# Step-size product, exit statistics, filler matmuls and the first weight split of a two-layer decoder trunk

**Profiler page.** The page is one execution under the profiler, slowest core; times in us unless marked ns, Lnnn a source line. Parts: engine busy times, 40 slices in busy tenths (PEclk is TensorE's granted clock), DMA queues, the critical chain, the costliest instruction groups (busy, mean ns, idle before and its releaser), DMA issues. The chain is left out here.

```text
span 1798.9 us, 31687 instructions
## 1 busy us (share of the span) xinstructions
PE 1713.7 (95%) x13660; PEld 1624.1 (90%) x13660; DVE 1028.6 (57%) x1233; ACT 785.5 (44%) x938; POOL 264.2 (15%) x151
## 2 busy tenths in 40 slices
PE   6999999999999989999999999999999999999998
PEld 6999988988886889999989999888888869899997
DVE  5545346777787554444354443658596874645433
ACT  5444244323366445443354432444334753544423
POOL 0111000032225001120011110000404240012100
PEclk8999999999999999999999999999999999999999
DMA  4444443544455435444434444344545363344442
GB/s 139 153 159 144 147 137 94 160 147 124 136 152 152 146 95 163 140 159 145 143 116 144 159 140 155 106 123 148 158 119 161 121 187 118 113 145 145 158 141 76
DMA packets 237478, 250.30 MB, mean 139 GB/s; under 512 B 6920, under 2 KB 221648, under 8 KB 237382
## 3 DMA queue, kind: packets, MB, share of 16 engines
q1 hardware_dynamic: 199264, 230.18, 40.3%
q10 hardware_dynamic: 38118, 18.72, 3.7%
HBM read 228.36 MB, written 20.52 MB: 138 GB/s over the span
## 5 line engine op out<-in xcount | busy, mean ns | idle before, releaser
L1079 DVE TENSOR_TENSOR WL<-RAW,WH 128x2048 fp32r<-128x2048 f32 x200 | 467.0, 2335 | 429.0 <-ACT WH L679 428.7
L1574 PE MATMUL PS<-XH,WH 128*128 128x320 f32 x2144 | 682.2, 318 | 5.0 <-ACT KF L813 2.3
L1576 PE MATMUL PS<-XH,WL 128*128 128x320 f32 x2144 | 665.6, 310 | 0.0
L1575 PE MATMUL PS<-XL,WH 128*128 128x320 f32 x2144 | 665.5, 310 | 0.0
L679 ACT ACTIVATE WH<-RAW 128x2048 fp32r<-128x2048 f32 x200 | 382.6, 1913 | 552.6 <-PE PS L1576 552.3
L1574 PEld LDWEIGHTS PS<-XH,WH 128*128 128x128 f32 x2144 | 405.5, 189 | 27.3 <-issue 16.3
L1575 PEld LDWEIGHTS PS<-XL,WH 128*128 128x128 f32 x2144 | 405.6, 189 | 3.4 <-issue 1.2
L1576 PEld LDWEIGHTS PS<-XH,WL 128*128 128x128 f32 x2144 | 405.3, 189 | 0.0
L1574 PE MATMUL PS<-HH,WH 128*128 (+1 forms) x1056 | 335.1, 317 | 5.0 <-ACT SQS L1029 3.6
L1575 PE MATMUL PS<-HL,WH 128*128 (+1 forms) x1056 | 329.5, 312 | 0.0
L1576 PE MATMUL PS<-HH,WL 128*128 (+1 forms) x1056 | 329.5, 312 | 0.0
(11 more groups left out here) (289 smaller groups left out, 1517.0 us busy)
## 6 DMA issues: line engine op xcount, KB each, us to landing
RAW<-w_in SPq DMA_DIRECT2D x52, 1024.0 KB, 5.3
RAW<-ffn_w_gate SPq DMA_DIRECT2D x44, 1024.0 KB, 5.3
RAW<-ffn_w_up SPq DMA_DIRECT2D x44, 1024.0 KB, 5.3
RAW<-ffn_w_down SPq DMA_DIRECT2D x44, 1024.0 KB, 4.9
RAW<-w_out SPq DMA_DIRECT2D x16, 1024.0 KB, 4.9
SIN<-state_ssm SPq DMA_DIRECT2D x16, 512.0 KB, 4.3
ssm_sample<-SIN SPq DMA_DIRECT2D x16, 512.0 KB, 4.9
SIN<-state_hgrn ACTq DMA_DIRECT2D x12, 512.0 KB, 4.3
```

The costliest lines, as they stand in the source:

```text
L1079: V.tensor_tensor(WL[:, slot, :], RAW[:, slot, :], WH[:, slot, :].bitcast(F32), ALU.subtract).then_inc(lo_ready.sem, 1)
L1574: pe.matmul(out, wh, hi, start=first, stop=False)
L1575: pe.matmul(out, wh, lo, start=False, stop=False)
L1576: return pe.matmul(out, wl, hi, start=False, stop=last_)
```

**Starting point.**

| what | value |
|---|---|
| median of three runs | 1798.49 us |
| the profiled execution | 1800.72 us, span 1798.9 us |
| TensorE busy | 1713.7 us, 95% of the span |
| VectorE, ScalarE, GpSimd busy | 57%, 44%, 15% |
| mean granted TensorE clock | 0.983 |
| granted clock at 15 to 20 us, 20 to 25 us | 0.62, 0.50 |
| granted clock at 266 to 272 us (first mixer unit) | 0.50 |
| granted clock at 294 to 296 us (third mixer unit) | 0.50 |
| granted clock at 274 to 290 us | 1.00 |

**Reference program.**

```python
def _rmsnorm(x, w):
    y = x * lax.rsqrt(jnp.mean(x * x, axis=-1, keepdims=True) + EPS)
    return y * w

def _swiglu(x, wg, wu, wd):
    return (jax.nn.silu(x @ wg) * (x @ wu)) @ wd

def _mixer(xn, lb, s_hg, s_ssm, s_conv, w_in, ..., w_out):
    u = xn @ w_in
    q, fr, iv, go, z, xbc, dt = jnp.split(u, PROJ_SPLITS, axis=-1)
    ...
    dt = jax.nn.softplus(dt + dt_bias)
    A = -jnp.exp(a_log)
    y, s_ssm_new = _ssd_chunked(xs, dt, A, Bh, Ch, s_ssm)
    y = (y + d_skip[:, None] * xs).reshape(Bsz, L, M_DINNER) * jax.nn.silu(z)
    y = _rmsnorm(y.reshape(Bsz, L, M_GROUPS, -1), ssm_norm_w.reshape(M_GROUPS, -1))
    return jnp.concatenate([o_hg, y], axis=-1) @ w_out, ...

def _layer(x, ...):
    h = x + 0.5 * _rmsnorm(_swiglu(_rmsnorm(x, gains[0]), f1g, f1u, f1d), gains[1])
    m, ... = _mixer(_rmsnorm(h, gains[2]), ...)
    h = h + _rmsnorm(m, gains[3])
    return h + 0.5 * _rmsnorm(_swiglu(_rmsnorm(h, gains[4]), f2g, f2u, f2d), gains[5])
```

**Modification.** Five things change. The first rows of `x` arrive in three transfers that are waited for one by one, and ScalarE rounds the first weight unit before the small exponentials, whose followers on VectorE become `lower_bounds`, called after the second split. The product for `dt` moves from behind the second mixer unit to behind the third, its transposed product into the middle of the fourth, and the split of the third unit's weights ahead of the rest of the norm. The exit statistics move from behind the third output unit to behind the first. `by_arrival` does its dense matmuls of a tile before its sum of squares, and starts the first tile when its rounded part is there. `hold_clock`, matmuls of an identity into unused columns of a bank, is called at the start, before the sums of the norms (3) and behind them (12).

```diff
@@ -303,7 +303,8 @@
     params_in = sig("params_in")
     params_turned = sig("params_turned")
     params_done = sig("params_done")
-    x_rows_in = sig("x_rows_in")
+    x_rows_in = tuple(sig(f"x_rows_in{n}") for n in range(3))
+    bank_free = sig("bank_free", 6)
     x_turned = sig("x_turned")
     lb_step = sig("lb_step")
     lb_exp = sig("lb_exp")
@@ -458,8 +459,9 @@
 
     @block.sync
     def _(sp):
-        sp.dma_start(XROW[:, 0:2, :], a["x_prompt"][0].rearrange("(n p) d -> p n d", p=P)).then_inc(x_rows_in.sem, 16)
-        sp.dma_start(XROW[0:NS, 2, :], a["x_sample"].rearrange("b t d -> (b t) d")).then_inc(x_rows_in.sem, 16)
+        for n in range(2):
+            sp.dma_start(XROW[:, n, :], a["x_prompt"][0, n * P:(n + 1) * P, :]).then_inc(x_rows_in[n].sem, 16)
+        sp.dma_start(XROW[0:NS, 2, :], a["x_sample"].rearrange("b t d -> (b t) d")).then_inc(x_rows_in[2].sem, 16)
         def fetch_columns(l, w, u, c0):
 
             slot, n, _ = u
@@ -703,6 +705,7 @@
             for n, name in enumerate(("dt_bias", "a_log", "d_skip")):
                 act.dma_start(PROWC[:, n, :, :], a[name].rearrange("(o l) h -> o l h", o=1)).then_inc(params_in.sem, 16)
 
+        nc.scalar.preload_act_table_set("natural_log_exp_and_others")
         act.wait_ge(const_step.sem, 2)
         for s in (s2_stored, *hs_stored, *ms_stored, *sp_stored):
             copy(FREE[:], EPST[:]).then_inc(s.sem, 16)
@@ -712,11 +715,8 @@
             act.wait_ge(x_turned.sem, n + 1)
             copy(X[:, :, t0:t0 + tn],
                  PS[:, 2 * n:2 * n + 2, :].rearrange("p b (k t) -> p (b k) t", t=P)[:, :, 0:tn]).then_inc(x_ready.sem, 1)
+        split_hi(0, unit(0))
         act.wait_ge(lb_step.sem, 3)
-        nc.scalar.activation(LBW[:, 3:5], LBW[:, 3:5], ACT.Exp).then_inc(lb_exp.sem, 1)
-        nc.scalar.activation(PALL[:, :, C_A:C_A + MH], PS[:, 7, PROWC_AT + 2 * MH:PROWC_AT + 4 * MH].rearrange("p (l h) -> p l h", h=MH),
-                             ACT.Exp).then_inc(lb_exp.sem, 1)
-        split_hi(0, unit(0))
 
         def x_of(l, i, n):
 
@@ -738,11 +738,13 @@
                 nc.scalar.activation(SQ[:, k], X[:, k], ACT.Square).then_inc(presq_ready.sem, 1)
                 if n == 3:
                     split_hi(l, unit((U_UP1, U_IN, U_UP2)[i] + 1))
+            if l == 0 and i == 0:
+                nc.scalar.activation(LBW[:, 3:5], LBW[:, 3:5], ACT.Exp).then_inc(lb_exp.sem, 1)
+                nc.scalar.activation(PALL[:, :, C_A:C_A + MH], PALL[:, :, C_A:C_A + MH], ACT.Exp).then_inc(lb_exp.sem, 1)
             inverse_root(l, 2 * i + 1, RINV[:], PS[:, 7, 0:T])
             if i == 1:
+                split_hi(l, ahead(unit(U_IN)))
                 for c in range(4):
-                    if c == 1:
-                        split_hi(l, ahead(unit(U_IN)))
                     act.wait_ge(xn_ready.sem, xn_ready.after(l, 2 * c + 2))
                     copy(XH[:, 2 * c:2 * c + 2], XN[:, 2 * c:2 * c + 2]).then_inc(xh_ready.sem, 1)
 
@@ -808,6 +810,7 @@
                     if c == 0:
                         return
                     act.wait_ge(fs_ready.sem, fs_ready.after(l, 2))
+                    act.wait_ge(dtp_ready.sem, dtp_ready.after(l, 1))
                     h, ps = slice(0, HG), FS[:]
                 nc.scalar.activation(pre[:, h], ps, ACT.Sigmoid).then_inc(fsig_ready.sem, 1)
                 nc.scalar.activation(kf[:, h], ps, ACT.Sigmoid, scale=-1.0).then_inc(fsig_ready.sem, 1)
@@ -1021,24 +1024,24 @@
             for g in range(2):
                 act.wait_ge(yz_ready.sem, yz_ready.after(l, g + 1))
                 nc.scalar.activation(SQS[:, 4 * g:4 * g + 4], Z[:, 4 * g:4 * g + 4], ACT.Square).then_inc(sqs_ready.sem, 1)
-            split_hi(l, unit(U_OUT + 2))
-            split_hi(l, unit(U_OUT + 3))
-            split_hi(l, unit(U_OUT + 4))
             act.wait_ge(sstat_ready.sem, sstat_ready.after(l, 1))
             for b, t, n in SPARE:
-                nc.scalar.activation(SQS[:, 0:2, t:t + n], PS[:, b:8:4, T:T + n], ACT.Ln, bias=EPST[:], scale=2.0 / D
+                nc.scalar.activation(SQS[:, 0:2, t:t + n], PS[:, b:4:2, T:T + n], ACT.Ln, bias=EPST[:], scale=2.0 / D
                                      ).then_inc(sroot_ready.sem, 1)
             act.wait_ge(sroot_ready.sem, sroot_ready.after(l, 2))
             nc.scalar.activation(SQS[:, 0:2], SQS[:, 0:2], ACT.Exp, scale=-0.5).then_inc(srinv_ready.sem, 1)
+            split_hi(l, unit(U_OUT + 2))
             act.wait_ge(co_stored.sem, co_stored.after(l, 32))
             for c in range(4):
+                if c == 2:
+                    split_hi(l, unit(U_OUT + 3))
                 act.wait_ge(ysn_ready.sem, ysn_ready.after(l, 2 * c + 2))
                 copy(HH[:, 8 + 2 * c:10 + 2 * c, :], Z[:, 2 * c:2 * c + 2]).then_inc(yh_ready.sem, 1)
 
             for s in ms_stored + sp_stored:
                 act.wait_ge(s.sem, s.after(l, s.per_layer))
             act.wait_ge(s2_stored.sem, s2_stored.after(l, 32))
-            for i in range(5, 9):
+            for i in range(4, 9):
                 split_hi(l, unit(U_OUT + i))
 
         for l in range(LAYERS):
@@ -1134,10 +1137,11 @@
         V.tensor_copy(PALL[:, :, C_CW:C_LBF], PS[:, 7, 0:96].rearrange("p (l c) -> p l c", l=2)).then_inc(params_done.sem, 1)
         pc = PS[:, 7, PROWC_AT:PROWC_AT + 6 * MH].rearrange("p (n l h) -> p n l h", n=3, l=LAYERS)
         V.tensor_copy(PALL[:, :, C_DTB:C_DTB + MH], pc[:, 0]).then_inc(params_done.sem, 1)
+        V.tensor_copy(PALL[:, :, C_A:C_A + MH], pc[:, 1]).then_inc(params_done.sem, 1)
         for h in range(2):
             r = slice(HD * h, HD * h + HD)
             V.tensor_copy(PALL[r, :, C_DSK:C_DSK + PAIRS], pc[r, 2, :, h::2]).then_inc(params_done.sem, 1)
-        dve.wait_ge(params_done.sem, 6)
+        dve.wait_ge(params_done.sem, 7)
 
         V.tensor_scalar(PALL[:, :, C_GAIN + 8:C_GAIN + 16], PALL[:, :, C_GAIN + 8:C_GAIN + 16], 0.5, None, ALU.mult).then_inc(params_done.sem, 1)
         V.tensor_scalar(PALL[:, :, C_GAIN + 40:C_GAIN + 48], PALL[:, :, C_GAIN + 40:C_GAIN + 48], 0.5, None, ALU.mult).then_inc(params_done.sem, 1)
@@ -1146,24 +1150,27 @@
         dve.wait_ge(lb_step.sem, 1)
         V.tensor_tensor(LBW[:, 3], LBW[:, 0], LBW[:, 2], ALU.subtract).then_inc(lb_step.sem, 1)
         V.tensor_tensor(LBW[:, 4], LBW[:, 1], LBW[:, 2], ALU.subtract).then_inc(lb_step.sem, 1)
-        dve.wait_ge(lb_exp.sem, 2)
...
+        dve.wait_ge(params_done.sem, 9)
+
+        def lower_bounds():
+
+            dve.wait_ge(lb_exp.sem, 2)
...
+            dve.wait_ge(lb_step.sem, 13)
 
         def pre_norm(l):
 
@@ -1176,8 +1183,8 @@
             for k in range(DT_):
                 V.scalar_tensor_tensor(XN[:, k], X[:, k], gain(l, 2, k), RINV[:], ALU.mult, ALU.mult).then_inc(xn_ready.sem, 1)
                 if k == 3:
+                    split_lo(l, ahead(unit(U_IN)))
                     low(0)
-                    split_lo(l, ahead(unit(U_IN)))
                 if k in (5, 7):
                     low(k // 2 - 1)
             low(3)
@@ -1207,6 +1214,8 @@
 
             def scale(n):
                 k = order[n]
+                if k == 6:
+                    dve.wait_ge(bank_free.sem, bank_free.after(l, 2 * i + 2))
                 V.scalar_tensor_tensor(MS[:, k], PS[:, k, 0:T], gain(l, 2 * i + 1, k), RINV[:], ALU.mult, ALU.mult).then_inc(scaled_ready.sem, 1)
 
             def add(n):
@@ -1388,8 +1397,7 @@
 
         def first_projected(l):
 
-            dve.wait_ge(dtp_ready.sem, dtp_ready.after(l, 1))
-            V.tensor_copy(DTR[:], PS[:, 7, 0:T]).then_inc(dtr_ready.sem, 1)
+            dve.wait_ge(unit_done.sem, unit_done.after(l, U_IN + 2))
             for c in range(2):
                 V.tensor_tensor(FS[:, 2 * c:2 * c + 2], PS[:, 2 * c:2 * c + 2, 0:T],
                                 RINV[:].rearrange("p (o t) -> p o t", o=1).broadcast_to([P, 2, T]), ALU.mult).then_inc(fs_ready.sem, 1)
@@ -1495,27 +1503,29 @@
             for g in range(2):
                 dve.wait_ge(sqssum_ready.sem, sqssum_ready.after(l, g + 1))
                 V.tensor_tensor(SQS[:, 4 * g], SQS[:, 4 * g], SQS[:, 4 * g + 1], ALU.add).then_inc(sqssum_ready.sem, 1)
-            split_lo(l, unit(U_OUT + 2))
-            split_lo(l, unit(U_OUT + 3))
-            split_lo(l, unit(U_OUT + 4))
             dve.wait_ge(srinv_ready.sem, srinv_ready.after(l, 1))
             for k in range(PAIRS):
                 V.scalar_tensor_tensor(Z[:, k], Z[:, k], col(C_SSN + k), SQS[:, k // 4], ALU.mult, ALU.mult).then_inc(ysn_ready.sem, 1)
+                if k == 1:
+                    split_lo(l, unit(U_OUT + 2))
             for c in range(4):
+                if c == 2:
+                    split_lo(l, unit(U_OUT + 3))
                 dve.wait_ge(yh_ready.sem, yh_ready.after(l, c + 1))
                 V.tensor_tensor(HL[:, 8 + 2 * c:10 + 2 * c, :], Z[:, 2 * c:2 * c + 2], HH[:, 8 + 2 * c:10 + 2 * c, :].bitcast(F32),
```

(104 more changed lines are left out.)

**After the run.** The edit saved 1.5% of the run time.

The kernel with the change took 1773.74 us (median of four runs, 1772.43 to 1774.21) against 1798.40 us for the kernel before, timed beside it. The ratio is 0.9848, 95% interval [0.9831, 0.9865]: 24.7 us less by the medians. The prediction was 1770 us.

What follows compares the result with a forecast made beforehand. TensorE, busy for 95% of the span, was taken to bound the kernel, so only waits at norms and half-speed matmuls could be won. The terms summed to 29 us, so 1769 us; predicted 1770 us, range 1761 to 1784 us.

Steps and rivals of the forecast that it cites:

- The boundaries: Five boundaries between sub-layers: fillers in the wait for the squares keep the clock up, 2.5 us each, 12.5 us in all.
- The step-size product: Mixer, behind the third unit: no 3.8 us wait for XN, no 1.5 us at half clock; 4.5 us a layer, 9 us.
- The exit statistics: Mixer's output units: squares summed before the first unit ends, so the 1.8 us wait per layer goes; 3.6 us.
- The start: First weight split: some 2.5 us earlier by splitting before the exponentials, up to 3 us from a kept clock; counted 4 us.
- The way to the other side: Mixer: later product delays fifth unit and queued splits by over 4.5 us, fillers end too early; then about 1803 us.

**Why the prediction was right.**

The kernel got 24.7 us faster by the medians (1798.4 to 1773.7 us) and 26.5 us by the spans of the two profiled runs; 29 us were forecast. The cause is what the forecast named: TensorE bounds the kernel, and the change removes waits of TensorE and stretches at half clock (1.2 GHz). The largest piece, 10.0 us, is the head of the mixer (from the end of its first unit to the start of its fifth), where the wait of 3.76 us ahead of the step-size product and some 1.5 us of lost clock behind it are gone in both layers. The next, 7.5 us, are the five boundaries between sub-layers, where the wait stays but filler matmuls keep the clock up. The mean granted clock rose from 0.983 to 0.996; as an estimate from these shares and the spans, TensorE stood at half clock for some 61 us before and 14 us after. The fall of its idle time from 85.2 to 50.8 us does not measure the gain, because some 22 us of fillers now lie in the waits. The sum came near in part by luck: the boundaries were forecast 5.0 us too high, and the other terms and a last norm that was not counted (0.7 us) gave some 2.4 us more than forecast. The terms, one by one:

**The boundaries, forecast 12.5 us, measured 7.5 us: the term that was mis-sized.** The forecast was that fillers in the wait keep the clock up and save 2.5 us at each of five. The mechanism held. Without the 15 fillers round each norm the five boundaries took 6.1 us more, with tiles of 2.66 us, and with the fillers but the old order of matmuls they took no longer (16.8 against 17.0 us). Two things were wrong in the size. First, I read one boundary and took five to be alike. The half-clock stretches before the change cost, over 1.42 us a tile, 2.96, 1.53, 2.36, 2.76 and 1.54 us, 11.2 us in all and not 15. Second, each boundary gave back 0.7 us of that: at full clock TensorE catches up with its producers. These two rows of VectorE's timeline after the change show the largest piece:

```profile
266.36 0.48 DVE L1224 TENSOR_TENSOR X<-X,MS 128x320 f32<-128x320 f32 x1
267.44 0.55 DVE L1200 SCALAR_TENSOR_TENSOR HL<-X,PALL,HH 128x320 fp32r<-128x320 f32 x1 [0.60 <-ACT HH L681]
```

VectorE waits 0.60 us for ScalarE, which rounds the next weights (1.90 us) between two tiles, and that tile took 1.82 us on TensorE. Half clock had hidden this. The new order of matmuls, of which I expected a few tenths, lets the first unit start 0.36 us earlier (4.60 against 4.96 us after the norm's first sum), yet beside the fillers it cost 0.27 us a boundary; why is not shown.

**The step-size product, forecast 9 us, measured 10.0 us in the head of the mixer: the sum was right, but the product's place is not the only remedy.** The forecast was that behind the third unit the product no longer waits for the normed values `XN`, 4.5 us a layer. In the kernel before, the timelines of VectorE and TensorE read:

```profile
286.38 2.29 DVE L1079 TENSOR_TENSOR WL<-RAW,WH 128x2048 fp32r<-128x2048 f32 x1 [0.95 <-ACT WH L679]
...
291.36 1.28 PE L1720 MATMUL PS<-MS,WDT 128*32 128x320 f32 x16 [3.76 <-issue]
```

In every run with the product behind the third unit this wait is gone and the head takes 23.6 or 23.7 us. The forecast did not see that other parts of the change shorten the same wait. With only the product back in its old place, the wait was 2.18 us instead of 3.76, the clock did not fall, and the head grew from 23.6 to 25.5 us, where it had been 28.6. So on top of the other parts the place is worth 1.9 us a layer, and with the product in its old place the other parts are worth 3.1 us, because the normed values are ready sooner. Splitting the third unit's weights earlier took 1.04 us off the wait (3.22 to 2.18 us). The new order in the first unit took off 0.54 us (3.76 to 3.22 us), and with it two pieces of work that had met on GpSimd and VectorE lie apart. Before the change, the timelines of the two read:

```profile
280.64 2.32 POOL L575 TENSOR_TENSOR SUF<-ONES 128x1280 f32<-128x1280 f32 x1 [98.96 <-PE PS L1576]
...
280.78 3.92 DVE L1177 SCALAR_TENSOR_TENSOR MS<-X,PALL,RINV 128x320 f32<-128x320 f32 x4 [3.40 <-ACT RINV L730]
```

and after it:

```profile
273.54 2.32 POOL L577 TENSOR_TENSOR SUF<-ONES 128x1280 f32<-128x1280 f32 x1 [96.13 <-PE PS L1597]
...
275.10 2.50 DVE L1184 SCALAR_TENSOR_TENSOR MS<-X,PALL,RINV 128x320 f32<-128x320 f32 x4 [2.00 <-ACT RINV L730]
```

Started 0.14 us apart, the first of the four scalings took 2.53 us; started 1.56 us apart, it took 1.11 us; the others took 0.54 us. Each time the first scaling ended 0.35 us after GpSimd's instruction, as if it had waited for its end; so it was in both layers of all eight traces, three kernels with the short distance and five with the long one. The Trainium skill, GPSIMD Engine Reference, Specifications, says that GpSimd's interfaces to SBUF are shared with VectorE and that they contend when VectorE's instruction has two inputs in SBUF. This scaling has two (`X` and `RINV`), and the trace agrees; no run moved GpSimd's instruction alone. With a wait of 2.18 us the clock stayed up in both layers, with 3.22 us it fell in one of two, and with 3.76 us in both. Each fall cost another 1.5 us or more. With product, split and order all back the head of the mixer took 28.6 and 29.6 us, the whole gain lost.

These worths do not add, since all three shorten one wait. With the product behind the third unit and only the old order of the first unit put back, the first scaling took 2.53 us again and the head still took 23.7 us in both layers: there the order is worth nothing. No run moved the product alone, with split and order as before. An estimate from the rows: the third unit's weights were ready at 288.67 us (286.38 and 2.29) and the second unit had ended at 287.60 us, so the third unit would have waited about 1.1 us for them, and the head would have taken about 24.7 us. By that the place alone would give some 3.9 of the 5.0 us, and the earlier split the rest.

**The exit statistics, forecast 3.6 us, measured 4.1 us.** Summed behind the first output unit, they were forecast to lose a wait of 1.8 us in each layer. With them put back behind the third output unit the 1.80 us wait stood there again in each layer, and the exit took 2.1 us more a layer.

**The start, forecast 4 us, measured 4.3 us, by another mixture.** The forecast was 2.5 us from the earlier split of the first weights, and up to 3 us more if fillers kept the clock up. The fillers there did not hold the clock: it was 0.51 at 15 to 22 us. Most of the gain is that TensorE's wait for the first weights ended at 16.92 and not at 20.30 us, 3.4 us earlier. About 0.6 us more, as an estimate from the tiles of the two timelines, comes from a shorter stretch of work at half clock behind it (until 21.8 us, before until 26.4 us). No run undid this part alone, so how it divides between the three transfers and the split ahead of the exponentials is not shown; the traces have the transposes 1.0 us and the rounding of the first weights 3.5 us earlier. The size is uncertain by half a microsecond or more: four kernels with the same start reached the first post-norm's sums at 255.87, 256.37, 256.83 and 257.05 us.

**The way to the other side** was that the later step-size product would hold up the fifth unit by more than it saved. It held it up by 0.20 us a layer.

**What to carry to other kernels.**

Read every place where a pattern repeats before multiplying the cost of one: the same wait of 3.6 us was followed by 1.5 to 3.0 us of lost clock. When an engine is sped up in one stage, ask next how fast its producers are; here they took back 0.7 us of each boundary. A wait may be shortened by what stands before it, such as an order of splits or an engine that shares a path, as well as by moving the instruction that waits. Putting one part back shows what it is worth on top of the others and not alone: here the product's place cost 1.9 us a layer when put back, while the estimate for the place alone is 3.9 us.

**What the runs showed of the hardware.**

The clock also fell where no change had been made. In the kernel after, within the mixer's middle (columns as above):

```profile
460.00:465.00 5.00, 4.24 (x23) 4.24 (x24) 1.98 (x3) 3.25 (x7) 1.55 (x4) 0.71 0.77 254
...
1386.00:1396.00 10.00, 10.00 (x62) 9.80 (x63) 9.56 (x17) 6.00 (x14) 0.00 (x0) 0.83 0.32 107
```

Before the first, TensorE had had waits of 1.85, 1.17 and 1.95 us within 22 us; before the second it had worked for 11 us since its last wait, one of 0.91 us. Each of the two cost about 1.5 us: in the layer where no fall came at the place of the first, the stage took 33.9 us, and where one came 35.4 us, with the same waits around it. They come in another place in another run. The profiled run with the exit statistics back had one of the two, at 461 us, and that with the step-size product alone back had neither. Both had a fall elsewhere; in the latter run:

```profile
460.00:465.00 5.00, 3.05 (x24) 2.79 (x23) 4.01 (x4) 4.13 (x9) 1.55 (x4) 1.00 0.70 213
1315.00:1320.00 5.00, 5.00 (x50) 4.96 (x37) 4.93 (x10) 0.24 (x1) 0.00 (x0) 0.66 0.57 197
1386.00:1396.00 10.00, 10.00 (x76) 9.28 (x76) 10.00 (x19) 7.73 (x14) 0.00 (x0) 1.00 0.38 133
```

This one cost nothing: it lay among waits for VectorE, one of 1.17 us vanished and the next shrank from 1.95 to 1.37 us, and the stage took 21.4 us with and without it.

Two costly falls against none hide 3.0 us, more than most parts of this change. That is why the spans put the step-size product's place at 0.9 us (1773.3 against 1772.4), where its stage shows 3.8 us. For the exit the spans show 1.8 us and its stage 4.1 us: one costly fall less hides 1.5 us, and a start that was 1.0 us shorter in that run hides the rest. The medians of four runs, 3.1 and 3.9 us, come nearer. A change this small is read from the stage that was changed, with medians beside it, and not from two spans.

Another surprise was how differently the clock answers to an idle stretch of about 3 us: after a wait of 3.22 us it fell in the first layer and not in the second of one and the same run.
